# State-space scan: D x written into y ahead of each unit, VectorE adding in place with four 64-column instructions per carried part and state

**Profiler page.** How to read it: one execution, slowest core, us unless ns; L and a number is a source line. 1 busy time by engine, 2 the same in 40 slices (tenths; PEclk the granted TensorE clock), 3 DMA queues, 4 the chain that set the end, 5 groups by cost and what they waited for, 6 DMA issues and landing times. The chain is left out here.

```text
span 3297.2 us, 42389 instructions
## 1 busy us (share of the span) xinstructions
PE 3134.9 (95%) x17000; PEld 2051.0 (62%) x17000; DVE 1368.3 (41%) x2165; ACT 979.6 (30%) x2192; POOL 858.9 (26%) x602
## 2 busy tenths in 40 slices
PE   7999999999999999999899799888999999899999
PEld 4778887778733333337687333333777767678887
DVE  4038877884221111115874221111627864443321
ACT  4111225763222121214463201001443342432212
POOL 5333334760001101032401000000432224234443
PEclk9999999999999999999999899999999999999999
DMA  7544455444399999984303999999222323132230
GB/s 262 181 147 141 161 194 173 164 144 154 139 364 404 393 397 395 402 298 154 139 2 135 371 421 421 421 421 385 100 87 86 106 83 142 58 115 102 76 137 37
DMA packets 273040, 701.47 MB, mean 213 GB/s; under 512 B 16112, under 2 KB 63052, under 8 KB 270284
## 3 DMA queue, kind: packets, MB, share of 16 engines
q1 hardware_dynamic: 264588, 676.63, 53.7%
q0 software_dynamic: 6528, 16.78, 2.0%
q10 hardware_dynamic: 1728, 5.33, 0.4%
HBM read 649.39 MB, written 49.32 MB: 212 GB/s over the span
## 5 line engine op out<-in xcount | busy, mean ns | idle before, releaser
L794 PE MATMUL ps<-h_parts,weights_high 128*128 128x512 f32 (+3 forms) x2560 | 737.7, 373 | 2.9 <-PEq L270 2.6
L135 POOL TENSOR_TENSOR weights_low<-ring,weights_high 128x1024 fp32r<-128x1024 f32 (+1 forms) x209 | 510.9, 2448 | 721.3 <-ACT weights_high L128 709.5
L794 PEld LDWEIGHTS ps<-h_parts,weights_high 128*128 128x128 f32 (+2 forms) x2560 | 461.6, 188 | 107.2 <-issue 15.2
L794 PE MATMUL ps<-h_parts,weights_low 128*128 128x512 f32 (+2 forms) x1280 | 476.0, 372 | 0.0
L2517 PE MATMUL ps<-area 128*64 128x512 f32 (+1 forms) x1728 | 298.7, 595 | 0.2
L794 PEld LDWEIGHTS ps<-h_parts,weights_low 128*128 128x128 f32 (+1 forms) x1280 | 240.2, 188 | 45.9
L128 ACT ACTIVATE weights_high<-ring 128x1024 fp32r<-128x1024 f32 x135 | 141.1, 1053 | 253.0 <-PE ps L794 234.0
L2517 PEld LDWEIGHTS ps<-area 128*64 128x64 f32 (+1 forms) x1728 | 88.0, 123 | 195.2 <-issue 195.2
L2732 PE MATMUL ps<-area 128*64 128x512 f32 x832 | 188.9, 607 | 15.3 <-ACT area L2823 7.0
L794 PE MATMUL ps<-weights_high,h_parts 128*128 128x512 f32 x608 | 196.4, 398 | 0.5 <-DVE h_parts L3837 0.5
L1282 DVE SCALAR_TENSOR_TENSOR area<-area,param_columns 128x772 f32<-128x772 f32 x128 | 184.2, 1439 | 9.9 <-issue 0.4
(11 more groups left out here) (542 smaller groups left out, 5016.5 us busy)
## 6 DMA issues: line engine op xcount, KB each, us to landing
area<-in_moe_w SPq DMA_DIRECT2D x106, 2048.0 KB, 23.8
ring<-in_moe_w SPq DMA_DIRECT2D x51, 2048.0 KB, 24.1
weight_parts<-in_moe_w SPq DMA_DIRECT2D x34, 2048.0 KB, 24.2
ring<-in_ada_w SPq DMA_DIRECT2D x24, 2048.0 KB, 8.5
ring<-in_ssd_in_w SPq DMA_DIRECT2D x12, 2048.0 KB, 8.1
ring<-in_w_in SPq DMA_DIRECT2D x11, 2048.0 KB, 7.7
ring<-in_w_ffn_in SPq DMA_DIRECT2D x10, 2048.0 KB, 7.8
area<-x_dram SPq DMA_DIRECT2D x12, 1024.0 KB, 7.5
```

The costliest lines, as they stand in the source:

```text
L135: pool.tensor_tensor(lo, views[k][:, ks, cols], hi, ALU.subtract).then_inc(self.low_p, 1)
L794: mm = pe.matmul(out, a, b, start=start and n == 0, stop=stop and n == 2)
```

**Timings so far.**

| what | value |
|---|---|
| median of 3 runs | 3294.72 us (3293.17 to 3295.81) |
| span of the profiled execution | 3297.2 us |
| TensorE busy over the span | 3134.9 us (95%) |
| VectorE busy over the span | 1368.3 us (41%) |
| GpSimd busy over the span | 858.9 us (26%) |
| 575 to 595 us, inside the scan: TensorE, VectorE, ScalarE, GpSimd busy | 18.86, 18.31, 13.90, 15.43 us of 20 |
| 495 to 725 us: weight loads of L1422 waiting for L1604 | 18.1 us in 30 waits, the longest 1.2 |

**Reference program.**

```python
def ssd_chunked(xs, dt, A, Bm, Cm, h0):
    ...
    x = xs.reshape(b, nc, Q, SSD_GROUPS, SSD_HPG, SSD_HEADDIM)
    dtc = dt.reshape(b, nc, Q, SSD_GROUPS, SSD_HPG)
    Bc = Bm.reshape(b, nc, Q, SSD_GROUPS, D_STATE)
    Cc = Cm.reshape(b, nc, Q, SSD_GROUPS, D_STATE)
    a = jnp.moveaxis(dtc * A.reshape(SSD_GROUPS, SSD_HPG), 2, -1)
    acum = jnp.cumsum(a, axis=-1)
    tri = jnp.tril(jnp.ones((Q, Q), dtype=bool))
    seg = jnp.exp(jnp.where(tri, acum[..., :, None] - acum[..., None, :], -jnp.inf))
    xdt = x * dtc[..., None].astype(x.dtype)
    cb = jnp.einsum('bclgn,bcsgn->bcgls', Cc, Bc)
    y_diag = jnp.einsum('bcgrls,bcsgrp->bclgrp', cb[:, :, :, None] * seg, xdt)
    decay_end = jnp.exp(acum[..., -1:] - acum)
    states = jnp.einsum('bcsgn,bcgrs,bcsgrp->bcgrpn', Bc, decay_end, xdt)
    chunk_decay = jnp.exp(acum[..., -1])

    def step(h, inp):
        dec, st = inp
        return dec[..., None, None] * h + st, h

    h_last, h_prev = lax.scan(step, h0, (jnp.moveaxis(chunk_decay, 1, 0), jnp.moveaxis(states, 1, 0)))
    h_prev = jnp.moveaxis(h_prev, 0, 1)
    y_off = jnp.einsum('bclgn,bcgrpn,bcgrl->bclgrp', Cc, h_prev, jnp.exp(acum))
    y = (y_diag + y_off).reshape(b, L, SSD_HEADS, SSD_HEADDIM)
    return y, h_last

def ssd_mixer(...):
    ...
    yc_f, hc_f = ssd_chunked(xc, dtc[:, :, 0], A[0], Bc, Cc, h0)
    yl_f, _ = ssd_chunked(xl, dtl[:, :, 0], A[0], Bl, Cl, hc_f)
    yc_b, hc_b = ssd_chunked(flip(xc), flip(dtc[:, :, 1]), A[1], flip(Bc), flip(Cc), h0)
    yl_b, _ = ssd_chunked(flip(xl), flip(dtl[:, :, 1]), A[1], flip(Bl), flip(Cl), hc_b)

    def finish(y_f, y_b, xs, z):
        bb, L = xs.shape[:2]
        y = y_f + flip(y_b) + D_skip[:, None] * xs
        y = y.reshape(bb, L, D_INNER).astype(z.dtype)
        return rmsnorm(y * jax.nn.silu(z), norm_w) @ out_w
```

**Modification.** For each group GpSimd writes D x straight into y (or adds it to what the forward direction left there) ahead of the unit, once in one of the two directions; the order is set by the list `in_turn`. A full unit's part within the chunk is added into y by VectorE, in place, and then the carried part by four instructions of 64 columns, one for each head, which multiply by that head's column of exp(acum) and add. States are decayed and added by four such instructions instead of one multiply and one add over 256 columns. GpSimd no longer adds full backward units to y; slim backward units it still adds. The buffers for the product and for the backward sums are gone.

```diff
--- before.py
+++ after.py
@@ -1307,9 +1307,14 @@
     has_state = lambda n: units[n][2] < NT - 1
     so_far = lambda test: list(itertools.accumulate(int(test(n)) for n in range(len(units))))
     y_count, st_count = so_far(has_y), so_far(has_state)
-    add_count = so_far(lambda n: units[n][1] == 1 and has_y(n))
+    add_count = so_far(lambda n: units[n][1] == 1 and n in slim_nth)
     skips = lambda n: (units[n][4] % 4 == 3) == (units[n][1] == 1)
-    skip_count = so_far(skips)
+    unit_of = {(d, c, g): n for n, (m, d, i, c, g) in enumerate(units)}
+    in_turn = [0]
+    for n in range(len(units)):
+        in_turn += [k for k in (n + 1, n) if k < len(units) and (k in nth) == (k > n) and skips(k)]
+    skip_at = {n: k + 1 for k, n in enumerate(in_turn)}
+    skips_through = lambda m: max(skip_at[n] for n in skip_at if units[n][0] <= m)
     scaled_steps = [m for m, (d, i, c) in enumerate(steps) if i < NT - 1]
     with Stage(env, base) as st:
         xs = st.sb("x_tokens", [P, 2, DI])
@@ -1329,8 +1334,7 @@
         picks, blocks_ = st.sb("group_rows", [P, 2 * G]), st.sb("block_of_row", [P, HPG])
         dsk, dx = st.sb("d_skip", [P, H]), st.sb("d_times_x", [P, W])
         d_in, skip_s = st.sem("d_in"), st.sem("skip_added")
-        y1, ys = st.sb("y_off", [P, W]), st.sb("y_slim", [P, 2, W])
-        y2 = st.sb("y_sum", [P, 2, W])
+        y1, ys = st.sb("other_group_rows", [P, 2 * G]), st.sb("y_slim", [P, 2, W])
         acT_s, acT_h, acT_l = st.sem("acum_turned"), st.sem("acum_turned_high"), st.sem("acum_turned_low")
         blocked = st.sem("acum_by_blocks")
         sums, sums_e, sums_v = st.sem("sums"), st.sem("sums_exp"), st.sem("sums_neg")
@@ -1367,7 +1371,7 @@
                     sp.wait_ge(st_s, st_count[(m - 1) * G - 1])
                 sp.dma_start(bk[:, m % 2, :], env.b_dram[c, :, :]).then_inc(b_in[m % 2], 16)
                 if m >= 2:
-                    sp.wait_ge(skip_s, skip_count[(m - 1) * G - 1])
+                    sp.wait_ge(skip_s, skips_through(m - 2))
                 sp.dma_start(xs[:, m % 2, :], env.x_dram[c, :, :]).then_inc(x_in[m % 2], 16)
                 if m == 1:
                     env.ring_.load_to(sp, len(env.ring_.ends) + SLOTS)
@@ -1519,37 +1523,48 @@
                 if m in scaled_steps:
                     scale_x(m, 2 * q, 2 * q + 2)
 
+            def d_times(n, dst):
+
+                m, d, i, c, g = units[n]
+                if m not in scaled_steps:
+                    pool.wait_ge(x_in[m % 2], 16 * (m // 2 + 1))
+                return pool.tensor_tensor(hv(dst), hv(xs[:, m % 2, g * W:(g + 1) * W]),
+                                          dsk[:, g * HPG:(g + 1) * HPG].unsqueeze(2).broadcast_to([P, HPG, HD]), ALU.mult)
+
+            def skip(n):
+
+                m, d, i, c, g = units[n]
+                yv = t.y[:, c, g * W:(g + 1) * W]
+                written = (d == 1 or n not in nth) and c != steps[0][2]
+                pool.drain()
+                last = d_times(n, dx if written else yv)
+                if written:
+                    pool.drain()
+                    y_free(pool, n if d == 0 else unit_of[(0, c, g)])
+                    last = pool.tensor_tensor(yv, yv, dx, ALU.add)
+                last.then_inc(skip_s, 1)
+
             scale_pair(0, 0)
             scale_pair(0, 1)
             pool.wait_ge(d_in, 16)
+            skip(0)
             for n, (m, d, i, c, g) in enumerate(units):
-                yv = t.y[:, c, g * W:(g + 1) * W]
                 if g in (5, 7):
                     scale_pair(m + 1, (g - 5) // 2)
                 elif g in (0, 2):
                     scale_pair(m, g // 2 + 2)
+                if n + 1 in nth and skips(n + 1):
+                    skip(n + 1)
+                if n in nth:
+                    continue
                 if skips(n):
-
-                    fresh = d == 0 and not has_y(n)
-                    if m not in scaled_steps:
-                        pool.wait_ge(x_in[m % 2], 16 * (m // 2 + 1))
+                    skip(n)
+                if d == 1 and has_y(n):
+                    yv = t.y[:, c, g * W:(g + 1) * W]
                     pool.drain()
-                    last = pool.tensor_tensor(hv(yv if fresh else dx), hv(xs[:, m % 2, g * W:(g + 1) * W]),
-                                              dsk[:, g * HPG:(g + 1) * HPG].unsqueeze(2).broadcast_to([P, HPG, HD]), ALU.mult)
-                    if not fresh:
-                        pool.drain()
-                        if d == 0:
-                            y_free(pool, n)
-                        if d == 0 or c != steps[0][2]:
-                            last = pool.tensor_tensor(yv, yv, dx, ALU.add)
-                    last.then_inc(skip_s, 1)
-                if d == 1 and has_y(n):
-
-                    pool.drain()
+                    y_free(pool, unit_of[(0, c, g)])
                     y_free(pool, n)
-                    new = y2[:, nth[n] % 2, :] if n in nth else ys[:, slim_nth[n] % 2, :]
-                    old = dx if skips(n) and c == steps[0][2] else yv
-                    pool.tensor_tensor(yv, old, new, ALU.add).then_inc(yadd_s, 1)
+                    pool.tensor_tensor(yv, yv, ys[:, slim_nth[n] % 2, :], ALU.add).then_inc(yadd_s, 1)
 
         @block.vector
         def _(dve):
@@ -1557,9 +1572,9 @@
             dve.tensor_reduce(blocks_, env.ident[:].rearrange("p (j h) -> p h j", h=HPG), AX.X, ALU.add)
             dve.tensor_reduce(picks, env.ident[:, 0:2 * H].rearrange("p (g h) -> p g h", h=HPG), AX.X, ALU.add)
             dve.drain()
-            dve.tensor_reduce(y1[:, 0:2 * G], env.ident[:, 2 * H:P].rearrange("p (g h) -> p g h", h=HPG), AX.X, ALU.add)
+            dve.tensor_reduce(y1, env.ident[:, 2 * H:P].rearrange("p (g h) -> p g h", h=HPG), AX.X, ALU.add)
             dve.drain()
-            dve.tensor_tensor(sel, picks, y1[:, 0:2 * G], ALU.add)
+            dve.tensor_tensor(sel, picks, y1, ALU.add)
             dve.wait_ge(sums_e, 1)
             for d in range(2):
                 v = ps[:, d, 0:NT * 2 * H].rearrange("p (t h) -> p t h", t=NT)[:, :, d * H:(d + 1) * H]
@@ -1589,28 +1604,27 @@
             weights(0)
             for n, (m, d, i, c, g) in enumerate(units):
                 hs = d * H + g * HPG
-                heads = lambda x: x[:, c, hs:hs + HPG].unsqueeze(2).broadcast_to([P, HPG, HD])
                 if n in nth:
-                    u = nth[n]
-                    weights(u + 1)
-                    if d == 1 and u >= 2 and units[full[u - 2]][1] == 1:
-                        dve.wait_ge(yadd_s, add_count[full[u - 2]])
-
-                    dst = t.y[:, c, g * W:(g + 1) * W] if d == 0 else y2[:, u % 2, :]
+                    weights(nth[n] + 1)
+                    yv = t.y[:, c, g * W:(g + 1) * W]
+                    dve.wait_ge(skip_s, skip_at[n if n in skip_at else unit_of[(0, c, g)]])
                     dve.wait_ge(y_s, y_count[n])
+                    last = dve.tensor_tensor(yv, ps[:, 4 + n % 2, W:2 * W], yv, ALU.add)
                     if i > 0:
-                        dve.tensor_tensor(four(y1, HD), four(ps[:, 4 + n % 2, 0:W], HD), heads(ea), ALU.mult)
                         dve.drain()
-                        dve.tensor_tensor(dst, ps[:, 4 + n % 2, W:2 * W], y1, ALU.add).then_inc(full_s, 1)
-                    else:
-                        dve.tensor_copy(dst, ps[:, 4 + n % 2, W:2 * W]).then_inc(full_s, 1)
+                        for h in range(HPG):
+                            w = slice(h * HD, (h + 1) * HD)
+                            last = dve.scalar_tensor_tensor(yv[:, w], ps[:, 4 + n % 2, w], ea[:, c, hs + h:hs + h + 1], yv[:, w],
+                                                            ALU.mult, ALU.add)
+                    last.then_inc(full_s, 1)
                 if has_state(n):
                     dve.wait_ge(st_s, st_count[n])
                     sv, new = state[:, g * W:(g + 1) * W], state_at(st_count[n])
                     if i > 0:
-                        dve.tensor_tensor(four(sv, HD), four(sv, HD), heads(dec), ALU.mult)
-                        dve.drain()
-                        dve.tensor_tensor(sv, new, sv, ALU.add).then_inc(new_s, 1)
+                        for h in range(HPG):
+                            w = slice(h * HD, (h + 1) * HD)
+                            last = dve.scalar_tensor_tensor(sv[:, w], sv[:, w], dec[:, c, hs + h:hs + h + 1], new[:, w], ALU.mult, ALU.add)
+                        last.then_inc(new_s, 1)
                     else:
                         dve.tensor_copy(sv, new).then_inc(new_s, 1)
```

**Forecast.** VectorE and TensorE together were taken to bound the scan. 32 pairs at +0.1 us (+3), eight pairs without states (+2) and GpSimd's last adds ending 1 us earlier summed to about +4: 3298 us, range 3284 to 3316.

**Effect.** Change in run time: +0.17%.

The changed kernel took 3300.78 us, median of 12 runs (3297.03 to 3307.46), against 3294.23 us for the kernel before in the same comparison: 6.6 us more, ratio 1.0017 with a 95% interval of 1.0009 to 1.0025. It is slower by a little, and the interval excludes no change.

A forecast was written before the change was run, and what follows sets the result against it.

The forecast's parts named there:

- The price of the new instruction: VectorE's 64-column instruction with one scalar: estimated at 0.19 us each, 2.3 us for the twelve of a pair.
- a free scalar: VectorE, new instructions at 0.14 us: VectorE falls to TensorE's period, about 10 us won, 3284 us.
- the price of two scalars: VectorE, new instructions at 0.23 us: the twelve take 2.8 us, each pair loses 0.6, 3317 us.
- the net loss of the 32 pairs with states: VectorE in the scan: 2.8 us added against 2.7 removed per pair, +0.1 us each, +3 us over 32 pairs.
- The exchange of instructions: VectorE per pair with two states: multiplies and adds of about 2.5 us go; an add (0.5) and twelve instructions (2.3) come.
- the slowed multiply of the states: VectorE's SBUF-only multiply, slowed by GpSimd to 0.517 us from 0.41 alone: removing it saves 0.2 us per pair.
- The pairs without states: Eight pairs of the scan that update no states: about +0.3 us each, +2 us.
- The tail: GpSimd's last adds into y: they end some 1 us earlier.
- GpSimd's adds set no pair's period: GpSimd in the scan: it loses over half of its adds into y, which were said to set no pair's period.
- The rival: TensorE held by the chain from y product to y bank release, 0.49 + 0.77 us for 0.49 + 0.34; no chance given.

**Why the prediction was right on the whole, and which term was mis-sized.**

The forecast was 3298 us, about 4 us slower, in a range of 3284 to 3316, with the largest of its three chances, 0.38, on less than 0.2% either way. Measured were 3300.78 against 3294.23 us, 6.6 us or 0.2% slower, ratio 1.0017 (1.0009 to 1.0025).

**The main cause** of the loss is that the carried part of y now costs VectorE 0.43 us more in each of 40 pairs, some 17 us, of which the states give back 11. The reason is the price of splitting: an instruction of 64 columns with one scalar costs 0.19 us from start to start, one of 256 columns 0.39, so four cost twice as much as one. VectorE sets the pace of the scan's pairs, and TensorE follows. With each state updated by a single 256-column instruction, which leaves out the decays of three heads in four and changes nothing else, the kernel took 3281.29 us, 19.5 less than the changed kernel, and its pairs ran at 3.75 us, which is TensorE's own period. With the carried part of y added by a single one, which leaves out three heads' factors, it took 3286.70 us.

**The two halves of the change work against each other.** With the state instructions alone the kernel took 3283.58 us, 11 less than before; with y alone 3313.55 us, 19 more. Together they make +8, measured was +6.6. For a state, four instructions (0.77 us) replace a multiply, a drain and an add (0.49 + 0.34 = 0.83 us, more where GpSimd slowed the multiply). For y, an add with drain and four instructions (0.49 + 0.77 = 1.26 us) replace a multiply with drain and an add (0.83). That is the 0.43 us per pair, and putting y's half in or leaving it out moved the time by 17 to 19 us. By the scan alone, in one profiled execution each, the halves are less additive: 198.1 us before, 190.6 with the states' half, 217.7 with y's, 205.4 with both, so -7.5 and +19.5 against +7.2. With y's half alone the multiply that GpSimd slows is still there, and took 602 ns on average for 517 before. Fusing pays where four instructions replace three steps, and loses where one of the three, the add, stays and four come on top.

**The price of the new instruction** was estimated at 0.19 us, between 0.14 for an add of 64 columns without a scalar, itself an estimate, and 0.23 for an instruction with two scalars elsewhere in the kernel, eight of which started 0.23 us apart. The trace shows 0.19, so neither of the forecast's two other cases came about (a free scalar and 3284 us, the price of two scalars and 3317). That it hit is in part luck: no row had an instruction with one scalar, and the 0.23 is a mean over two shapes, as four of the eight have 64 columns and stand 0.25 us from the next start, and four have 32 columns and 0.22. What served was to take the distance between starts; the duration of the new instructions, 0.275 us, would have made the twelve 3.3 us instead of 2.3 and forecast a loss several times the measured one.

**The term that was mis-sized** is the net loss of the 32 pairs with states: 0.1 us each, 3 us, was forecast, and the trace gives 0.10 forward and 0.29 backward, 6.3 us. The exchange of instructions came out near the forecast. Counted by the distances between starts over these 32 pairs, y's instructions cost 13.9 us more and the states' 11.6 us less, a net loss of 2.3. In that the slowed multiply of the states gave back 0.2 us per pair, as forecast from its mean of 517 ns against 414 alone, though not evenly (16 pairs each; mean ns):

```profile
L1611 DVE TENSOR_TENSOR area<-area 128x256 f32<-128x256 f32 x32 | 17.8, 555 | 0.0
```

```profile
L1611 DVE TENSOR_TENSOR area<-area 128x256 f32<-128x256 f32 x31 | 14.9, 481 | 0.4 <-PE ps L1442 0.4
```

The first row is 550 to 618 us, forward, where it gave back 2 x 0.14 = 0.28 us per pair; the second 640 to 706 us, backward, where it gave back 2 x 0.07 = 0.14. The other 4 us are two terms that the forecast put at nothing. The weights' add, which reads two operands from SBUF and which GpSimd slows too, cost 1.5 us more in these pairs; and VectorE now idles 2.4 us more ahead of its add into y, 1.8 of them in the one new wait for GpSimd's D x.

**The pairs without states** were given +0.3 us each; four cost +1.27 us at the end of forward, 0.32 each, and the three measured at the end of the scan +0.5 each. **The start of each direction** was not in the sum and gave back 0.35 and 1.33 us: there VectorE copied 256 columns out of PSUM and now adds them at the same price, 0.34 us from start to start, and in the stretch at the turn from forward to backward the 4.2 us pair of before is 3.0. **The tail** gained 0.16 us, not 1. So the forecast total lies near the measured one partly by luck: the pairs with states lost 3 us more than forecast, and the two starts gave back 1.7 us that were not in the sum.

**That GpSimd's adds set no pair's period** did not hold for that pair at the turn. In the kernel before, one state product of TensorE there waited 1.1 us for the x that GpSimd scales (L1514), and GpSimd had done two D x and their adds into y just ahead of it:

```profile
L1442 PE MATMUL ps<-area 128*128 128x256 f32 x160 | 47.1, 382 | 1.6 <-POOL area L1514 1.1 <-DVE area L1604 0.3 <-DVE area L1613 0.2
```

The pair took 4.2 us in the two kernels that keep the old code for y, and 2.9 to 3.0 in the four that have the new one: 1.2 us. No run took the work off GpSimd and changed nothing else, so what it is worth by itself is not shown; GpSimd's busy time in the scan fell from 153 to 109 us. What was not foreseen is that the work left over still slowed VectorE as much: the weights' add went from a mean of 830 ns in the kernel before to the 869 of the changed kernel, over the whole scan:

```profile
L1585 DVE TENSOR_TENSOR weight_parts<-weight_parts 128x512 f32<-128x512 f32 x48 | 39.9, 830 | 3.2 <-ACT weight_parts L1481 3.1
```

**The rival**, that the longer chain until the y bank is free holds TensorE, does not fit: with y's chain left as the change makes it, single-instruction states brought TensorE back to 3.75 us per pair, and its weight loads' waits for that bank fell from 28.3 to 4.1 us. So they wait there for a VectorE that is late with its other work.

**What to carry to other kernels.**

Replace a multiply over a broadcast operand by one instruction per scalar only where the sum of starts comes out lower: count each instruction as a fixed part and its columns, here about 0.12 us and 1.04 ns a column (from 0.19 us for 64 and 0.39 us for 256 columns), and take distances between starts, not durations. Judge the halves of a change apart: this one's states were worth 11 us alone, and went in together with a loss of 17 to 19 us. Work taken from an engine that is not the bound brings little (1.2 us can be seen here, in one pair) and costs time when it is paid for on the engine that is.

**What the runs showed of the hardware.**

The new instructions read one operand of 64 columns from SBUF and one from PSUM, beside their scalar, and GpSimd never slowed them. The 256 of the states in the changed kernel (ns min/median/max):

```profile
L1626 DVE SCALAR_TENSOR_TENSOR area<-area,ps x256: 269/273/278, 550.9 to 713.0; 128x64 f32<-128x64 f32 x128
```

In the kernel before, the multiply with both operands in SBUF ran from 414 to 1115 ns in the same place. Of its 64 instructions 35 took over 440 ns; all of these began while a GpSimd instruction ran, and each ended 279 to 287 ns after that one had ended. The Trainium skill, "SBUF — State Buffer", section "SBUF: two separate sides", says that a VectorE instruction with two SBUF inputs and a GpSimd instruction that reads SBUF take turns at a shared pair of ports, each holding it for its whole length. The rows and ends above agree with it.

The slowing depends on who starts when, and not on GpSimd's load alone: with only y changed GpSimd was less busy in the scan than before, 108.8 us for 153.3, and the states' multiply had a median of 551 ns for 448.

The Trainium skill, "VectorE: DVE Perf Modes", section "Rules for kernel authors", advises of chained instructions to "Minimize op *count*, not sems". This case's trace agrees for the split into heads: four starts of 0.19 us for one of 0.39. The same row also advises against fusing for speed. There the measurement differs and decides: one fused instruction of 256 columns took 0.39 us for the 0.83 of multiply, drain and add, and even four fused ones took 0.77.
